# Attention scores as single fp32 products in a one-core decoder layer

### What does this kernel compute?

```python
def reference(x, attn_norm, w_in, moba_out_norm, dil_out_norm, w_out,
              ffn_norm, w_gate, w_up, w_down, final_norm):
    h = rmsnorm(x, attn_norm)
    qkv = jnp.einsum('bsd,de->bse', h, w_in).reshape(B, S, 3, N_HEADS, HEAD_DIM)
    q = rope(qkv[:, :, 0])
    k = rope(qkv[:, :, 1])
    v = qkv[:, :, 2]
    a = N_HEADS_MOBA
    o_moba = moba_attention(q[:, :, :a], k[:, :, :a], v[:, :, :a])
    o_dil = dilated_mixture(q[:, :, a:], k[:, :, a:], v[:, :, a:])
    o_moba = rmsnorm(o_moba.reshape(B, S, -1), moba_out_norm)
    o_dil = rmsnorm(o_dil.reshape(B, S, -1), dil_out_norm)
    mixed = jnp.concatenate([o_moba, o_dil], axis=-1)
    x = x + jnp.einsum('bse,ed->bsd', mixed, w_out)
    h = rmsnorm(x, ffn_norm)
    g = jnp.einsum('bsd,df->bsf', h, w_gate)
    u = jnp.einsum('bsd,df->bsf', h, w_up)
    x = x + jnp.einsum('bsf,fd->bsd', jax.nn.silu(g) * u, w_down)
    return rmsnorm(x, final_norm)
```

### Which lines change?

All scores become one fp32 product each. ACT writes the turned queries and keys once, in fp32, to qkT, which lies where qkT_hi lies; the fp32 copies of the first halves (qkT_first), the rounded parts and the rests of queries and keys are not made. One semaphore (qk_ready) takes the place of three. The feed-forward part goes on using the space of qkT_hi and qkT_lo.

```diff
--- before.py
+++ after.py
@@ -182,22 +182,18 @@
     6: [("rope", 0, 0, 0)],
     9: [("rope", 0, 0, 1)],
     12: [("rope", 0, 1, 0)],
-    13: [("turn", 0, 0, 0)],
-    16: [("turn", 0, 0, 1), ("rope", 0, 1, 1)],
-    17: [("turn", 0, 1, 0)],
+    16: [("rope", 0, 1, 1)],
     18: [("score", 0, 0)],
-    21: [("squares", 0, 0), ("turn", 0, 1, 1)],
+    21: [("squares", 0, 0)],
     23: [("squares", 0, 1), ("rsum", 0, 0), ("score", 0, 1)],
     24: [("score", 0, 2)],
     25: [("rope", 1, 0, 0), ("squares", 0, 2), ("rope", 1, 0, 1), ("squares", 0, 3)],
     27: [("squares", 0, 4)],
     28: [("rope", 1, 1, 0)],
-    29: [("turn", 1, 0, 0)],
-    30: [("turn", 1, 0, 1)],
     31: [("rsum", 0, 1), ("rope", 1, 1, 1)],
     32: [("squares", 0, 5), ("score", 1, 0)],
-    34: [("squares", 1, 0), ("turn", 1, 1, 0)],
-    37: [("squares", 1, 1), ("turn", 1, 1, 1)],
+    34: [("squares", 1, 0)],
+    37: [("squares", 1, 1)],
     38: [("rsum", 1, 0)],
     39: [("norm", 0, 0), ("norm", 0, 1)],
     40: [("score", 1, 1)],
@@ -293,9 +289,10 @@
         rope_a = sb("rope_a", [P, GW])
         rope_b = sb("rope_b", [P, GW])
         vals = sb("vals", [P, 2, SH, GW])
+        with nc.sbuf_tensor("qkT", [P, 2, HPAIRS, SEQ], f32) as qkT:
+            pass
         qkT_hi = sb("qkT_hi", [P, 2, HPAIRS, SEQ], f32r)
         qkT_lo = sb("qkT_lo", [P, 2, HPAIRS, SEQ], f32r)
-        qkT_first = vals[:, 1, :, :].rearrange("p a (h s) -> p a h s", h=HPAIRS)
         probs = sb("probs", [P, 4, NB])
         room = sb("room", [P, ROOM])
         landed = room[:, 0:LANDINGS * NB].rearrange("p (l i c) -> p l i c", l=LANDINGS, i=JS)
@@ -427,9 +424,7 @@
         p_turned = sem("p_turned")
         in_p = [sem(f"in_p{i}") for i in range(LANDINGS)]
         turned = sem("turned")
-        qk_first = sem("qk_first")
-        qk_lo = sem("qk_lo")
-        qk_hi = sem("qk_hi")
+        qk_ready = sem("qk_ready")
         scored = sem("scored")
         max_ready = sem("max_ready")
         exp_done = sem("exp_done")
@@ -658,9 +653,9 @@
                         pe.wait_ge(in_tab, 16)
                     pe.wait_ge(*((rotated, n + 1) if n > 1 else (q_scaled, s + 1)))
                     if (qk_i, s) == (1, 0):
-                        pe.wait_ge(qk_first, 2 * g + 1)
+                        pe.wait_ge(qk_ready, 4 * g + 1)
                     elif g:
-                        pe.wait_ge(*((qk_lo, 4) if qk_i else (max_ready, SC_TILES)))
+                        pe.wait_ge(*((qk_ready, 4) if qk_i else (max_ready, SC_TILES)))
                     for p in range(HPAIRS):
                         ins = pe.transpose(bank[TURN_BANK[qk_i][s]][:, p * P:(p + 1) * P],
                                            rot[:, qk_i, s, p * P:(p + 1) * P], ident_ja if qk_i else ident)
@@ -668,9 +663,7 @@
                 elif kind == "score":
                     _, g, u = it
 
-                    pe.wait_ge(*((qk_lo, g * 4 + 4) if u else (qk_first, 2 * g + 2)))
-                    if u == 0:
-                        pe.wait_ge(qk_lo, g * 4 + 2)
+                    pe.wait_ge(qk_ready, g * 4 + (4 if u else 3))
                     done = (g * 3 + u) * 2
                     if u < 2 and done:
                         pe.wait_ge(max_ready, done)
@@ -684,13 +677,7 @@
                             dst = bank[SCORE_BANKS[u][r]][:, i * keys:(i + 1) * keys]
                             q_at = (rows, 0, head // 2, slice(half * P, (half + 1) * P))
                             k_at = (rows, 1, head // 2, slice(0, keys))
-                            if u == 0:
-                                ins = pe.matmul(dst, qkT_first[rows, 0, head // 2, :],
-                                                qkT_first[rows, 1, head // 2, :], start=True, stop=True)
-                                continue
-                            pe.matmul(dst, qkT_hi[q_at], qkT_hi[k_at], start=True, stop=False)
-                            pe.matmul(dst, qkT_hi[q_at], qkT_lo[k_at], start=False, stop=False)
-                            ins = pe.matmul(dst, qkT_lo[q_at], qkT_hi[k_at], start=False, stop=True)
+                            ins = pe.matmul(dst, qkT[q_at], qkT[k_at], start=True, stop=True)
                     ins.then_inc(scored, 1)
                 elif kind == "values":
                     _, g, u = it
@@ -703,7 +690,7 @@
                     if g and u == 0:
                         pe.wait_ge(max_ready, 2 * SC_TILES)
                     elif u == 1 and not g:
-                        pe.wait_ge(qk_lo, 8)
+                        pe.wait_ge(qk_ready, 8)
                     kb = keys // P
 
                     for i in range(NB // keys):
@@ -1030,11 +1017,7 @@
                         act.wait_ge(scored, 3)
                     src = bank[TURN_BANK[qk_i][s]][:].rearrange("p (h s) -> p h s", h=HPAIRS)
                     scale = 1.0 if qk_i else HEAD_DIM ** -0.5
-                    if s == 0:
-                        act.activation(qkT_first[:, qk_i, :, :], src, ACT.Copy, scale=scale).then_inc(qk_first, 1)
-                        act.wait_ge(qk_first, 2 * g + qk_i + 1)
-                        src, scale = qkT_first[:, qk_i, :, :], 1.0
-                    act.activation(qkT_hi[:, qk_i, :, s * P:(s + 1) * P], src, ACT.Copy, scale=scale).then_inc(qk_hi, 1)
+                    act.activation(qkT[:, qk_i, :, s * P:(s + 1) * P], src, ACT.Copy, scale=scale).then_inc(qk_ready, 1)
                 elif kind == "score":
                     _, g, u = it
                     for t in (2 * u, 2 * u + 1):
@@ -1335,17 +1318,6 @@
                             dve.tensor_scalar(rotary[:, s, :], tab[:, c:c + 2 * HEAD_DIM], rstd[:, s:s + 1], None,
                                               ALU.mult).then_inc(rotary_ready, 1)
                     rotate(*it[1:])
-                elif kind == "turn":
-                    _, g, qk_i, s = it
-                    at = (slice(None), qk_i, slice(None), slice(s * P, (s + 1) * P))
-                    dve.wait_ge(qk_hi, g * 4 + qk_i * 2 + s + 1)
-                    if s == 0:
-                        dve.tensor_tensor(qkT_lo[at], qkT_first[:, qk_i, :, :], qkT_hi[at].bitcast(f32),
-                                          ALU.subtract).then_inc(qk_lo, 1)
-                    else:
-                        dve.scalar_tensor_tensor(qkT_lo[at], bank[TURN_BANK[qk_i][s]][:].rearrange(
-                            "p (h s) -> p h s", h=HPAIRS), 1.0 if qk_i else HEAD_DIM ** -0.5,
-                            qkT_hi[at].bitcast(f32), ALU.mult, ALU.subtract).then_inc(qk_lo, 1)
                 elif kind == "score":
                     _, g, u = it
                     if it == ("score", 0, 0):
```

### What does the profiler show before the change?

One profiled execution on the slowest core, in us unless ns is written; L12 is line 12 of the kernel. 1 busy time (PEld: TensorE's weight loads), 2 busy tenths in 40 slices (PEclk: granted clock), 3 DMA queues, 4 the chain that ended last, 5 costly groups with the idle time before them and its releaser, 6 DMA issues.

```text
span 291.4 us, 4126 instructions
## 1 busy us (share of the span) xinstructions
PE 284.3 (98%) x1396; PEld 232.0 (80%) x1396; DVE 263.0 (90%) x422; ACT 190.2 (65%) x323; POOL 19.3 (7%) x31
## 2 busy tenths in 40 slices
PE   8999999999999999999999999999999999999992
PEld 4878888888888887888888878888888888888881
DVE  3888999999898999897598999999999999989894
ACT  5878668756796677856557665748484856756524
POOL 0001000000131320200000000000000000000033
PEclk9999999999999999999999999999999999999997
DMA  7999618798867976466846668595748392710003
GB/s 262 376 420 393 218 32 248 203 282 252 248 197 186 366 226 226 161 193 228 289 164 228 236 201 339 174 366 156 314 116 345 94 351 70 291 28 8 2 0 144
DMA packets 29797, 62.87 MB, mean 216 GB/s; under 512 B 3664, under 2 KB 17232, under 8 KB 28368
## 3 DMA queue, kind: packets, MB, share of 16 engines
q1 hardware_dynamic: 27760, 61.04, 61.4%
q10 hardware_dynamic: 2016, 1.57, 1.7%
HBM read 55.72 MB, written 1.11 MB: 195 GB/s over the span
## 4 chain that ended last, share of the span: by engine, by line
PE 89%; DMA 3%; DVE 3%; ACT 2%; POOL 1%; SPq 1%; issue 0%; POOLq 0%; DVEq 0%; ACTq 0%
PE bank L638 28%; PE bank L639 28%; PE bank L640 28%; DMA room<-in_first 3%; PE bank L715 2%; PE bank L665 1%; PE bank L688 1%; SPq L504 1%; DVE xs L1611 1%; PE bank L648 1%; ACT x_hi L987 1%; PE bank L691 0%; DVE rot L1616 0%; POOL xs L1695 0%; DVE w_lo L1267 0%
## 5 line engine op out<-in xcount | busy, mean ns | idle before, releaser
L638 PE MATMUL bank<-w_hi,x_hi 128*128 128x512 f32 x224 | 89.0, 398 | 0.1
L640 PE MATMUL bank<-w_hi,x_lo 128*128 128x512 f32 x224 | 87.4, 390 | 0.0
L639 PE MATMUL bank<-w_lo,x_hi 128*128 128x512 f32 x224 | 87.4, 390 | 0.0
L638 PEld LDWEIGHTS bank<-w_hi,x_hi 128*128 128x128 f32 x224 | 42.1, 188 | 10.8 <-DVE x_lo L1278 0.7
L640 PEld LDWEIGHTS bank<-w_hi,x_lo 128*128 128x128 f32 x224 | 42.1, 188 | 8.9
L639 PEld LDWEIGHTS bank<-w_lo,x_hi 128*128 128x128 f32 x224 | 42.1, 188 | 8.1
L1267 DVE TENSOR_TENSOR w_lo<-raw,w_hi 128x1024 fp32r<-128x1024 f32 x32 | 38.4, 1212 | 1.6 <-ACT w_hi L954 1.5
L954 ACT ACTIVATE w_hi<-raw 128x1024 fp32r<-128x1024 f32 x32 | 32.5, 1048 | 10.2 <-issue 9.5
L1423 DVE TENSOR_TENSOR w_lo<-raw,w_hi 128x1024 fp32r<-128x1024 f32 x30 | 36.0, 1216 | 0.2
L1101 ACT ACTIVATE rope_b<-bank,rstd 128x256 f32<-128x256 f32 x22 | 10.4, 472 | 35.0 <-PE bank L640 35.0
L1084 ACT ACTIVATE w_hi<-raw 128x1024 fp32r<-128x1024 f32 x30 | 30.8, 1051 | 0.3 <-PE bank L640 0.3
(11 more groups left out here) (158 smaller groups left out, 480.8 us busy)
## 6 DMA issues: line engine op xcount, KB each, us to landing
raw<-in_weights SPq DMA_DIRECT2D x74, 512.0 KB, 5.4
room<-in_weights SPq DMA_DIRECT2D x9, 1024.0 KB, 7.4
room<-room SPq DMA_DIRECT2D x76, 64.0 KB, 2.1
room<-in_first SPq DMA_DIRECT2D x1, 1024.0 KB, 8.0
xs<-in_x SPq DMA_DIRECT2D x2, 512.0 KB, 10.1
rot<-turned_sums SPq DMA_DIRECT2D x8, 128.0 KB, 4.3
raw<-in_weights SPq DMA_DIRECT2D x1, 1024.0 KB, 6.4
room<-in_first SPq DMA_DIRECT2D x2, 384.0 KB, 4.7
```

Of the source, the lines that this page charges most:

```text
L638: pe.matmul(dst, a_hi, w1, start=first, stop=False)
L639: pe.matmul(dst, a_hi, w2, start=False, stop=False)
L640: return pe.matmul(dst, a_lo, w1, start=False, stop=last)
```

### What were the times without the change?

| what | value |
|---|---|
| median of 3 runs | 294.12 us (293.91 to 294.86) |
| the profiled execution's own time | 293.21 us |
| its span in the trace | 291.4 us |
| mean granted clock of PE | 0.994 |
| PE busy | 284.3 us (98%) |
| DVE busy | 263.0 us (90%) |
| ACT busy | 190.2 us (65%) |

### What was predicted before the run?

The prediction took PE, the matrix engine, as the bound: 0.38 us more in each of two head groups, together 0.8 us, with relief of DVE and ACT at zero, gave 294.9 us, range 293.9 to 295.7.

### Did it help?

The kernel needs nearly the same time, 0.28% more.

The changed kernel takes 295.08 us (median of 15 runs, 294.47 to 295.86), the kernel before, run beside it, 294.33 us (15 runs, 293.51 to 294.86). The ratio is 1.0028, with a 95% interval from 1.002 to 1.0035: slower by 0.8 us, between 0.6 and 1.0 us. The forecast was 294.9 us.

A forecast was written before the change was run, and what follows sets the result against it.

The forecast's parts named there:

- What an fp32 product costs: Scores over 256 keys on PE: two records per fp32 product, a step of 0.23 us, about 2.0 us per head group.
- the ends: Start and finish of a 256-key score stretch on PE: 0.15 us added to eight steps totalling 1.84 us.
- the price reaches the end: PE, busy 98% of the span: the extra 0.38 us per head group counts in full, together 0.8 us.
- The rival: 256-key scores: fixed cost per fp32 record, 16 records take 1.09 us, saving 2 x 0.53 us; 293.1 us; chance of faster 0.13.
- the relief: Eight subtractions off DVE and four rounding passes off ACT, none on the chain that ended last: priced at zero.
- the price of the products: 256-key scores on PE: 0.38 us more in each of two head groups, together 0.8 us.

### Why the forecast came out, and which step of it missed

The main cause of the measured rise is PE's own time for the scores over 256 keys. Three rounded products took 1.62 us in a head group, the single fp32 products take 1.93 and 1.92 us. With three rounded products put back (without the rests), and all else of the change kept, the time was that of the kernel before (294.27 against 294.21 us, ratio 0.9999, interval 0.9989 to 1.001).

**What an fp32 product costs.** The prediction said that an fp32 product leaves two records, each with twice the time on a column, so that a record of 256 columns costs what a rounded one costs at 512. This held: 389 ns against 390 ns. The stretch of sixteen such records grew from 1.09 us at 128 columns to 1.93 us at 256. With each product issued twice it grew by another 1.83 us, which is 0.229 us for each of the eight steps of two records side by side, where the prediction had 0.23. The prediction had 2.0 us for the whole stretch, 0.07 too much: it put 0.15 us at the ends, where 0.10 is left.

So a single fp32 product takes two steps of 0.229 us, where a rounded one takes one of 0.12 us (24 of them, two side by side, in the 1.62 us): it costs about as much as four rounded products, and it took the place of three. The Trainium skill states in "FP8 and Floating Point Precision", section "TensorE Precision Notes", that true fp32 takes four passes through the array. This case's trace agrees in the time: two records, each with twice the time on a column. "Fewer instructions" (PE has 16 records fewer) was no gain here, because the stretch grew with the columns.

**That the price reaches the end.** The prediction let PE's time through in full, as PE is busy for 98% of the span. With each of these products issued twice, the stretches grew by 1.83 and 1.84 us and the time came to 298.43 us, 4.2 us above the kernel before, whose stretches are 4.3 us shorter in all. The rival, by which a record is held by a fixed cost and the kernel ends at 293.1 us, is ruled out by the 1.93 us, where it would have had 1.09.

**That the relief is worth nothing.** DVE lost 4.3 us of work and ACT 2.2 us. The prediction priced this at zero, and that holds within about 0.3 us. With the rounded products and the relief the time did not fall (0.9999). With the fp32 products and the work put back, beside the changed kernel on one chip, the ratios to the kernel before were 1.0033 and 1.0031. An earlier set of runs of that kernel gave 1.0053; its trace takes 266.7 us from PE's first transposes to the end, as that of the changed kernel does, and the excess was not found again.

**The step that missed.** The prediction took the price of the products as the whole effect, two times 0.38 us, and no wait of PE for another engine. In the traces the products and the steps just behind them bring 0.70 us, and PE's wait for the last rest of the attention output (o_lo, what the rounded part leaves over) brings 0.40 us more: 1.0 to 1.1 us in the middle of the kernel, where 0.8 us was forecast. Before the change this rest was finished just ahead of its reader, without a wait. After it, PE is 0.7 us later by then, but the chain through ACT and DVE is 1.1 us later, as ACT starts 0.35 us later on issuing eight transfers of probabilities and spends 6.10 us instead of 5.36 us on it. The view of waits showed no wait there before, and a view of waits does not tell how little room was left. The wait came in each of the six traces with these fp32 products issued once, also with the work put back on ACT and DVE, and in none of the three others. In those three the issuing kept its 5.35 to 5.38 us, in the six it took 5.99 to 6.62.

The runs give 0.8 us with an interval from 0.6 to 1.0 us, and 0.9 us (0.6 to 1.2) in a second set. That the forecast of 0.8 us lies so close is partly chance: the products were priced a little too high and the wait was left out. How much of the measured rise is the wait could not be split off by timing; the three traces of the changed kernel put it at 0.3 to 0.4 us. Moving 1.2 us of other work away from ACT was to remove it and did not: the time stayed at 1.0031, issuing took 6.62 us in that trace, and the wait shrank by 0.1 to 0.2 us. So that the longer issuing causes the wait is worked out from the traces and not shown by a run. What makes the issuing longer stays open; SP, which issues four such transfers at the same moment, takes longer in the same six traces, 3.16 to 3.59 us instead of 2.5.

### What carries over to other kernels?

Count the time of a matmul's columns, not its instructions. One fp32 product in place of three rounded ones was dearer where the stretch grew with the columns, by 0.3 us for eight products over 256 columns here, and the work saved on engines off the chain bought nothing back. When a change moves PE, compare how late each other engine becomes at the next place where PE reads from it: a row that ends just ahead of its reader can become a wait.

### What had not been expected

The time that ACT takes to issue four transfers is not fixed: from 2.52 us to 3.62 us for the same four transfers in these traces, and ACT computes nothing meanwhile. Four that SP issues from the same moment took from 2.52 to 3.59 us. And the start varies by more than the change: PE's first transposes of the queries begin anywhere from 25.74 to 27.02 us in these traces. A span of one trace against another (291.4, 292.7, 293.6 us) says little here unless it is counted from a common event.
